# Selector matmuls of 104 rows, one mask matmul a head, and a convolution chunk shared by two engines

**Trace summary.** One profiled execution on the slowest core, in us unless ns is written; L12 is line 12 of the kernel. 1 busy time (PEld: TensorE's weight loads), 2 busy tenths in 40 slices (PEclk: granted clock), 3 DMA queues, 4 the chain that ended last, 5 costly groups with the idle time before them and its releaser, 6 DMA issues.

```text
span 1484.5 us, 18894 instructions
## 1 busy us (share of the span) xinstructions
PE 1441.7 (97%) x7406; PEld 1210.0 (82%) x7406; DVE 1138.4 (77%) x938; ACT 956.9 (64%) x844; POOL 83.8 (6%) x107
## 2 busy tenths in 40 slices
PE   7999999999999999999999999999999999999996
PEld 6977999988877788888878888878888888888774
DVE  5874545445655788888888898888888888889985
ACT  4434443433643677877787777787787777777773
POOL 7200000003001200000000000000000000001100
PEclk9999999999999999999999999999999999999998
DMA  9611555558533799999999999999999999999970
GB/s 276 213 58 57 158 183 171 192 185 320 211 114 114 270 413 401 375 394 377 377 359 379 383 368 379 390 348 387 376 360 405 375 367 388 375 384 372 399 267 30
DMA packets 156768, 443.57 MB, mean 299 GB/s; under 512 B 7840, under 2 KB 44920, under 8 KB 156680
## 3 DMA queue, kind: packets, MB, share of 16 engines
q1 hardware_dynamic: 152040, 425.47, 75.9%
q0 software_dynamic: 4496, 16.32, 2.8%
q10 hardware_dynamic: 144, 0.52, 0.1%
HBM read 427.02 MB, written 15.27 MB: 298 GB/s over the span
## 4 chain that ended last, share of the span: by engine, by line
PE 92%; DVE 3%; ACT 2%; issue 1%; DMA 0%; POOL 0%; DVEq 0%; POOLq 0%; SPq 0%; ACTq 0%
PE bank L1890 20%; PE bank L1873 13%; PE bank L1877 13%; PE bank L1876 13%; PE bank L1543 8%; PE bank L1545 8%; PE bank L1544 8%; PE bank L1902 2%; PE bank L1651 1%; DVE w_lo L1340 1%; DVE l_w L1037 1%; PE bank L1621 1%; ACT w_hi L927 1%; ACT l_w L757 1%; PE bank L1483 0%
## 5 line engine op out<-in xcount | busy, mean ns | idle before, releaser
L1340 DVE TENSOR_TENSOR w_lo<-ring,w_hi 128x2048 fp32r<-128x2048 f32 x336 | 767.7, 2290 | 116.2 <-ACT w_hi L927 116.1
L927 ACT ACTIVATE w_hi<-ring 128x2048 fp32r<-128x2048 f32 x336 | 644.1, 1918 | 134.9 <-PE bank L1873 84.5
L1873 PE MATMUL bank<-w_hi,x_hi 128*128 128x512 f32 x896 | 355.4, 397 | 3.8 <-issue 1.8
L1877 PE MATMUL bank<-w_hi,x_lo 128*128 128x512 f32 x896 | 349.5, 390 | 0.0
L1876 PE MATMUL bank<-w_lo,x_hi 128*128 128x512 f32 x896 | 348.8, 389 | 0.0
L1037 DVE TENSOR_TENSOR l_w<-ring,l_w 128x2048 fp32r<-128x2048 f32 x63 | 144.3, 2290 | 115.5 <-ACT l_w L757 115.5
L1873 PEld LDWEIGHTS bank<-w_hi,x_hi 128*128 128x128 f32 x896 | 168.3, 188 | 42.7 <-DVE w_lo L1340 5.5
L1877 PEld LDWEIGHTS bank<-w_hi,x_lo 128*128 128x128 f32 x896 | 168.1, 188 | 36.1
L1876 PEld LDWEIGHTS bank<-w_lo,x_hi 128*128 128x128 f32 x896 | 168.5, 188 | 32.9
L757 ACT ACTIVATE l_w<-ring 128x2048 fp32r<-128x2048 f32 x63 | 120.4, 1913 | 68.5 <-PE bank L1543 56.4
L1543 PE MATMUL bank<-n_hi,l_w 128*128 128x256 f32 x544 | 152.7, 281 | 2.1 <-DVE n_lo L1029 1.8
(11 more groups left out here) (311 smaller groups left out, 1312.9 us busy)
## 6 DMA issues: line engine op xcount, KB each, us to landing
ring<-in_l_e_gate_dram SPq DMA_DIRECT2D x56, 2048.0 KB, 9.9
ring<-in_l_e_up_dram SPq DMA_DIRECT2D x56, 2048.0 KB, 9.9
ring<-in_l_e_down_dram SPq DMA_DIRECT2D x56, 2048.0 KB, 10.2
ring<-in_l_w_in_dram SPq DMA_DIRECT2D x12, 1024.0 KB, 8.6
ring<-in_l_w_gate_dram SPq DMA_DIRECT2D x11, 1024.0 KB, 5.2
ring<-in_l_w_up_dram SPq DMA_DIRECT2D x11, 1024.0 KB, 7.7
ring<-in_l_w_in_dram SPq DMA_DIRECT2D x5, 2048.0 KB, 9.3
ring<-in_l_w_down_dram SPq DMA_DIRECT2D x5, 2048.0 KB, 7.7
```

The lines of the kernel that those rows point to most:

```text
L927: act.activation(split_view(w_hi, u), unit_view(s, u), ACT.Copy).then_inc(hi_ready, 1)
L1340: dve.tensor_tensor(split_view(w_lo, u), unit_view(s, u), split_view(w_hi, u).bitcast(F32), ALU.subtract).then_inc(lo_ready, 1)
L1873: last = pe.matmul(o, x_hi[:, k, :], w[0][:, kk, :], start=(k == 0), stop=False)
L1877: last = pe.matmul(o, x_lo[:, k, :], w[0][:, kk, :], start=False, stop=(k == KD - 1))
```

**Old kernel.**

| what | before |
|---|---|
| time, median of 3 runs | 1491.52 us (1489.98 to 1492.94) |
| the profiled execution: its time | 1486.26 us |
| its span | 1484.5 us |
| TensorE busy | 1441.7 us (97%) |
| VectorE busy | 1138.4 us (77%) |
| ScalarE busy | 956.9 us (64%) |
| GpSimd busy | 83.8 us (6%) |
| TensorE's share of the chain that ended last | 92% |

**Reference program.**

```python
# layer 0, attention: c is the running sum of the log forget gates
c = jnp.cumsum(log_f, axis=-1)
logits = jnp.einsum("bhqd,bhkd->bhqk", q_blk, k) * scale
logits = logits + (c_blk[..., :, None] - c[..., None, :])
logits = jnp.where(key_pos[None, :] <= q_pos[:, None], logits, -jnp.inf)
p = jax.nn.softmax(logits, axis=-1)
...
# layer 0, convolution module
u = a * jax.nn.sigmoid(gate)
u = causal_depthwise_conv(u, dw_w, dw_b)          # 31 taps, 512 channels
u = jax.nn.silu(layer_norm(u, cln_g, cln_b))
...
# layer 1, mLSTM: decay matrix of a chunk, with the running maximum as stabiliser
dmat = jnp.where(tri, bcum[..., :, None] - bcum[..., None, :] + ic[..., None, :], -jnp.inf)
w_intra = jnp.exp(d_c - m_t[..., None]) * jnp.einsum("bhld,bhsd->bhls", q_, k_)
```

**Change tried.** The high and low halves of the gate sums share one tensor: high in rows 0 to 7, low in rows 96 to 103, zeros between. The selector gets 104 rows with a second diagonal from row 96 on, so that one matmul adds both halves. The two masks of a head become one matmul that writes both diagonal blocks of the bank. Of the last channel chunk, taps 0 to 16 stay on TensorE, over heads 0 to 3, and taps 17 to 30 go to VectorE after the bias has been added; VectorE now has taps between the maxima of heads 0 to 5, and the layer norm begins at head 7.

```diff
@@ -89,6 +89,8 @@
     for half in range(2):
         front.append([(wide(l1_w_out, half * TILE, TILE), 0, TILE)])
     T_OUT0, T_PAIR = 5, 7
+    PE_TAPS = 17
+    VECTOR_TAPS = 4 * TAPS - PE_TAPS
     T_DOWN = T_PAIR + PAIRS
     T_U = T_DOWN + DOWNS
     T_V1, T_O1, T_QK1, T_OUT1 = T_U + 2, T_U + 4, T_U + 6, T_U + 7
@@ -97,6 +99,8 @@
 
 
 
+    LOW_ROWS = 96
+    HL = LOW_ROWS + H
     halves = [(t, h) for t in range(T_OUT0) for h in range(2)]
     N_OUT0 = len(halves)
     halves += [(T_OUT0 + t, h) for h in range(2) for t in range(2)]
@@ -150,11 +154,11 @@
         upper = sb("upper", [P, P])
         ones = sb("ones", [P, P])
         ch_mean = layers("ch_mean", [P, P])
-        mask_qk = layers("mask_qk", [P, P], BF16)
+        mask_qk = layers("mask_qk", [P, 2, P], BF16)
         sel0 = layers("sel0", [2 * H, H])
-        mask_kq = layers("mask_kq", [P, P], BF16)
+        mask_kq = layers("mask_kq", [P, 2, P], BF16)
         ident_b = layers("ident_b", [P, P], BF16)
-        neg_sel = layers("neg_sel", [H, H, P], F32R)
+        neg_sel = layers("neg_sel", [HL, H, P], F32R)
         slot_no = sb("slot_no", [P, CAP])
         pick_order = sb("pick_order", [P, TT, NE])
         row_base = sb("row_base", [P, TT, NE])
@@ -175,13 +179,11 @@
         bf0 = sb("bf0", [P, H])
         bif1 = sb("bif1", [P, 2 * H])
         small = sb("small", [P, 40, TT * H])
-        cT_hi = layers("cT_hi", [H, T], F32R)
-        cT_lo = layers("cT_lo", [H, T], F32R)
+        cT_split = layers("cT_split", [HL, T], F32R)
         diag = nc.alloc_sbuf_tensor_at("diag", [P, TAPS, P], F32, offset=arena_at - 4 * (KD * T + TT * D))
         aT = layers("aT", [H, T])
         GT = layers("GT", [H, T])
-        GT_hi = sb("GT_hi", [H, T], F32R)
-        GT_lo = sb("GT_lo", [H, T], F32R)
+        GT_split = sb("GT_split", [HL, T], F32R)
         ss = sb("ss", [P, 8, TT])
         cur = sb("cur", [P, TT])
         flag = sb("flag", [P, 2], I32)
@@ -618,8 +620,8 @@
                                pattern=[[-1, P]], channel_multiplier=1).then_inc(ident_ready, 1)
             pool.memset(minus_half[:, :], -0.5).then_inc(pool_chain, 1)
             pool.memset(upper[:, :], 1.0).then_inc(pool_chain, 1)
-            pool.memset(mask_qk[:, :], 0.0).then_inc(pool_chain, 1)
-            pool.memset(mask_kq[:, :], 0.0).then_inc(pool_chain, 1)
+            pool.memset(mask_qk[:, :, :], 0.0).then_inc(pool_chain, 1)
+            pool.memset(mask_kq[:, :, :], 0.0).then_inc(pool_chain, 1)
             pool.memset(neg_sel[:, :, :].bitcast(F32), 0.0).then_inc(pool_chain, 1)
             pool.memset(ones[:, :], 1.0).then_inc(pool_chain, 1)
             pool.memset(ch_mean[:, :], 1.0 / CC).then_inc(pool_chain, 1)
@@ -635,12 +637,17 @@
 
             pool.affine_select(out=upper[:, :], in_=upper[:, :], compare_op=ALU.is_ge, fill=0.0, base=0,
                                pattern=[[1, P]], channel_multiplier=-1).then_inc(const_ready, 1)
-            pool.affine_select(out=mask_qk[:, :], in_=mask_qk[:, :], compare_op=ALU.is_ge, fill=NEG, base=0,
-                               pattern=[[-1, P]], channel_multiplier=1).then_inc(const_ready, 1)
-            pool.affine_select(out=mask_kq[:, :], in_=mask_kq[:, :], compare_op=ALU.is_ge, fill=NEG, base=0,
-                               pattern=[[1, P]], channel_multiplier=-1).then_inc(const_ready, 1)
+            pool.affine_select(out=mask_qk[:, :, :], in_=mask_qk[:, :, :], compare_op=ALU.is_ge, fill=NEG, base=0,
+                               pattern=[[0, 2], [-1, P]], channel_multiplier=1).then_inc(const_ready, 1)
+            pool.affine_select(out=mask_kq[:, :, :], in_=mask_kq[:, :, :], compare_op=ALU.is_ge, fill=NEG, base=0,
+                               pattern=[[0, 2], [1, P]], channel_multiplier=-1).then_inc(const_ready, 1)
             pool.affine_select(out=neg_sel[:, :, :], in_=neg_sel[:, :, :], compare_op=ALU.not_equal, fill=-1.0,
-                               base=0, pattern=[[-1, H], [0, P]], channel_multiplier=1).then_inc(const_ready, 1)
+                               base=0, pattern=[[-1, H], [0, P]], channel_multiplier=1).then_inc(pool_chain, 1)
+            pool.memset(cT_split[:, :].bitcast(F32), 0.0).then_inc(pool_chain, 1)
+            pool.memset(GT_split[:, :].bitcast(F32), 0.0).then_inc(pool_chain, 1)
+            pool.wait_ge(pool_chain, 16)
+            pool.affine_select(out=neg_sel[:, :, :], in_=neg_sel[:, :, :], compare_op=ALU.not_equal, fill=-1.0,
+                               base=-LOW_ROWS, pattern=[[-1, H], [0, P]], channel_multiplier=1).then_inc(const_ready, 1)
             pool.affine_select(out=ident_b[:, :], in_=ident_b[:, :], compare_op=ALU.not_equal, fill=1.0, base=0,
                                pattern=[[-1, P]], channel_multiplier=1).then_inc(const_ready, 1)
 
@@ -653,7 +660,7 @@
 
             pool.wait_ge(prm_ready, 2)
             pool.wait_ge(xT_ready, 4)
-            for j in range(TAPS):
+            for j in range(PE_TAPS):
                 pool.tensor_scalar(diag[:, j, :], ident[:, :], dww[:, j * NC4 + NC4 - 1:j * NC4 + NC4], None,
                                    ALU.mult).then_inc(diag_ready, 1)
             rstd_of_norm(1)
@@ -805,11 +812,11 @@
                                accum_out=S3(6)[:, 1, h:h + 1]).then_inc(exp_ready, 1)
                 if h >= 1:
                     copy_turned(h - 1)
-                if h == 5:
+                if h == 4:
                     act.wait_ge(conv_pe, 1)
                     act.activation(conv[:, NC4 - 1, :], ps[4][:, 0:T], ACT.Identity,
                                    bias=prm[:, C_DWB + NC4 - 1:C_DWB + NC4]).then_inc(conv_biased, 1)
-                if h == 6:
+                if h == 7:
                     act.wait_ge(lnc_ready, 1)
                     act.activation(lnsq, lnc, ACT.Square).then_inc(lnsq_ready, 1)
             copy_turned(H - 1)
@@ -1080,6 +1087,10 @@
                 for n in range(first, last):
                     paired = n < 2 * TAPS
                     j, c = (n // 2, n % 2) if paired else (n - 2 * TAPS, 2)
+                    if n >= 3 * TAPS:
+                        j, c = n - 3 * TAPS + PE_TAPS, NC4 - 1
+                    if n == 3 * TAPS:
+                        dve.wait_ge(conv_biased, 1)
                     w = dww[:, j * NC4 + c:j * NC4 + c + 1]
                     if n in (0, 2 * TAPS):
                         dve.wait_ge(u_ready, 1 + c // 2)
@@ -1091,9 +1102,8 @@
                         dve.scalar_tensor_tensor(out=conv[:, c, :], in0=upad[:, c, j:j + T], scalar=w,
                                                  in1=conv[:, c, :], op0=ALU.mult, op1=ALU.add).then_inc(conv_tap, 1)
 
-            VECTOR_TAPS = 3 * TAPS
-            ATT_HEADS, LATE = 4, 8
-            EARLY = VECTOR_TAPS - ATT_HEADS * LATE
+            LATE = (8, 8, 8, 8, 7, 7)
+            EARLY = VECTOR_TAPS - sum(LATE)
             for n in range(N_OUT0):
                 lo(n + SPLITS - 1)
                 if n == 0:
@@ -1121,8 +1131,9 @@
                     dve.tensor_copy(S(7), ps[0][:, 16:16 + TT * H]).then_inc(cum_copied, 1)
                 if n == 8:
                     dve.wait_ge(cumT_ready, 1)
-                    link(dve.tensor_copy(cT_hi[:, :], ps[0][0:H, 64:64 + T]))
-                    dve.tensor_tensor(cT_lo[:, :], ps[0][0:H, 64:64 + T], cT_hi[:, :].bitcast(F32),
+                    dve.wait_ge(const_ready, 5)
+                    link(dve.tensor_copy(cT_split[0:H, :], ps[0][0:H, 64:64 + T]))
+                    dve.tensor_tensor(cT_split[LOW_ROWS:HL, :], ps[0][0:H, 64:64 + T], cT_split[0:H, :].bitcast(F32),
                                       ALU.subtract).then_inc(cT_ready, 1)
                 if n >= 1:
                     conv_taps(EARLY * (n - 1) // 9, EARLY * n // 9)
@@ -1137,9 +1148,9 @@
 
             for h in range(H):
                 fox_max(h)
-                if h < ATT_HEADS:
-                    conv_taps(EARLY + h * LATE, EARLY + (h + 1) * LATE)
-                if h == 6:
+                if h < len(LATE):
+                    conv_taps(EARLY + sum(LATE[:h]), EARLY + sum(LATE[:h + 1]))
+                if h == 7:
                     dve.wait_ge(conv_tap, VECTOR_TAPS)
                     dve.wait_ge(ln_mean, 1)
                     dve.tensor_tensor(lnc, conv, ps[3][:, 0:T].unsqueeze(1).broadcast_to([P, NC4, T]),
@@ -1238,8 +1249,8 @@
 
             dve.tensor_tensor_scan(GT[:, :], aT[:, :], aT[:, :], 0.0, ALU.max, ALU.max).then_inc(gT_ready, 1)
             dve.wait_ge(gT_ready, 1)
-            link(dve.tensor_copy(GT_hi[:, :], GT[:, :]))
-            dve.tensor_tensor(GT_lo[:, :], GT[:, :], GT_hi[:, :].bitcast(F32), ALU.subtract).then_inc(gtsplit_ready, 1)
+            link(dve.tensor_copy(GT_split[0:H, :], GT[:, :]))
+            dve.tensor_tensor(GT_split[LOW_ROWS:HL, :], GT[:, :], GT_split[0:H, :].bitcast(F32), ALU.subtract).then_inc(gtsplit_ready, 1)
             lo(N_OUT1)
             lo(N_OUT1 + 1)
             dve.wait_ge(gt_back, 1)
```

(35 more changed lines are left out.)

**Estimate beforehand.** The prediction took TensorE to bound the kernel where the change acts. Attention -4.5, mLSTM -2.1 and front +0.8 summed to -5.8 us, so 1485.7 us, between 1481.5 and 1490.5; faster 0.71, same 0.21, slower 0.08.

**Effect.** New time over old: 0.9936, so faster.

The changed kernel took 1480.11 us, the median of 8 runs, against 1490.59 us for the kernel before in 8 runs. One of the eight took 2886.97 us, nearly twice as long for a reason that isn't known, and stands in the median but not in the ratio. The ratio is 0.9936, with a 95% interval of 0.992 to 0.9953: 9.5 us faster, between 7.0 and 11.9. (The two medians lie 10.5 us apart.) The execution that was profiled after took 1479.54 us with a span of 1477.9 us, against a span of 1484.5 us before.

A forecast was written before the change was run, and what follows sets the result against it.

The forecast's parts named there:

- Each low-half selector matmul saves its 0.12 us, so the mLSTM loop gains 2.1 us: mLSTM loop: a 0.12 us matmul falls away twice a head, 1.9 us, all regained; with a little for masks, 2.1.
- The masks count for nothing: Masks of each head: the saved ones were counted at nothing, since the one that stays is twice as wide.
- All of what the mLSTM loop saves reaches the end: mLSTM loop: all of the 1.9 us saved was expected back, since the stages behind are bound by TensorE too.
- The attention stage gives back 4.5 of 8.1 us: Attention loop: of 8.1 us taken off TensorE, 4.5 come back, with VectorE setting the pace of heads 0 to 5.
- 14 taps off TensorE are worth their 6.2 us, less the stalls: Convolution in the attention stage: 14 two-pass taps free 6.2 us; stalls of 2 us at head 4, 1.5 us at layer norm.
- The front costs 0.8 us: Before the first norm's power: GpSimd's second selector pass, 1.09 us, and two more fills put 0.8 us on the path.
- The rival: the clock falls for whole loops and makes the kernel slower: TensorE waits for VectorE, its clock falls for whole loops, about 10 us more, giving 1495 us; chance of slower 0.08.

**Why the change gained more than was forecast.**

The forecast was 1485.7 us, 5.8 us faster, with a range from 1481.5 to 1490.5 us; measured were 1480.11 us and a gain of 9.5 us. The direction was right, the size too small, and the time lies below the range.

The main cause of the outcome is the number of rows of the selector matmuls (the partitions that a matmul sums over), not the number of matmuls. With the selector and its operands merely filled up with zeros from 8 to 104 rows, and every matmul, mask and tap left as it was, the kernel took 1479.42 us against 1489.69, a ratio of 0.9926 (0.99 to 0.9952), as fast as the whole change at 0.9936 (0.992 to 0.9953). In its trace the mLSTM stretch, 26.9 and 26.5 us in two executions of the kernel before, fell to 22.9 us, 4.0 of the 5.4 us that the whole change gained there. The merges brought it to 21.5 us, which the times don't show: with rows and merges, but no moved taps, the ratio was 0.9939 (0.9919 to 0.9959).

Equal times are not equal sums, though. With the rows alone TensorE's mean clock over an execution was also higher (0.992 to 0.995, against 0.985 to 0.993 in the kernel before); where both had 0.992, three runs, the rows were worth some 4 us (1481.58 us against 1485.09 and 1486.14). The changed kernel got its gain at 0.987 to 0.989. What it gained beyond the mLSTM lies in the attention loop, where rows, merges and the granted clock mix.

Step by step:

- **Each low-half selector matmul saves its 0.12 us, so the mLSTM loop gains 2.1 us. This is the term that was mis-sized: it measured 5.4 us** (26.9 to 21.5 us). The forecast took the price from the cheapest row, a selector that follows another of 8 rows. The dear ones were next to it in the chain: 0.31 us for the high-half selector of 256 columns that follows a product of 128 rows, 0.25 us for the one of 128 columns, 0.16 us for the 128-row mask behind an 8-row selector. With 104 rows the same matmuls take 0.12, 0.12 and 0.07 us. So a change from 128 rows to 8 cost 0.13 to 0.19 us and the way back 0.07 to 0.09, and each head had two of each: 0.5 us of the 1.76 us that the scores, selectors and masks of one head took. Without these costs the block took 1.28 us; the merges took it to 0.97. When the merged selector was cut to 40 rows the costs came back (0.31 us for the selector and 0.23 for the mask, a block of 1.25). The Trainium skill, in TensorEngine Tiling (Array Packing), section Key Properties, says that changing the tiling mode drains TensorE. The 40-row run agrees, with 0.19 us on the way in and 0.09 on the way back; that the change of rows is such a change of mode no run shows by itself.
- **The same term in two parts.** Up to the start of the last head, where the clock was 1.00 before and after, the mLSTM stretch fell by 3.5 us (20.8 to 17.3), which is still above the forecast of 2.1 for the whole. The other 1.9 us came from the last head and what follows it (6.1 to 4.2 us), at a clock of 0.50 before and 0.59 after: at that level the block of the head fell from 3.02 to 1.51 us.
- **The masks count for nothing.** Wrong for the same reason: two masks of 0.16 us became one of 0.14.
- **All of what the mLSTM loop saves reaches the end.** Not so: in the first seven heads 0.79 us a head (1.76 less 0.97) are 5.5 us, of which the 3.5 came back, because the chain then goes through ScalarE and VectorE from the first head on, where before it stayed on TensorE up to the seventh.
- **The attention stage gives back 4.5 of 8.1 us.** In the first pair of profiles it gave 2.6 (44.6 to 42.0 us). Against a second execution of the kernel before, whose loop took 47.7 us at a lower granted clock, it was 5.7. So 4.5 lies between the two, and neither confirms it. The pace was foreseen: VectorE sets it over heads 0 to 5, with a wait of 1.73 us for the bias where 2 were estimated.
- **14 taps off TensorE are worth their 6.2 us, less the stalls.** On top of the selectors they brought nothing that the times show: without them the kernel took 1479.89 us against 1489.69 (0.9939, 0.9919 to 0.9959), and in the trace its attention loop was 4.1 us shorter, 37.9 us. By themselves they gave 3.1 us (0.9979, 0.9964 to 0.9993). Why TensorE's relief isn't felt has two parts in the traces. One is the clock: with the taps on VectorE, TensorE waits (from 100 to 102 us it is busy for 0.96 of 2 us, with all taps on it throughout), its granted clock then falls to 0.50 from 102 to 112 us and 0.51 from 112 to 119, and the eight matmuls of the channel mean take 2.96 us. With matmuls of no use in these waits the clock was 1.00 and the loop 40.0 us instead of 42.0. The other is VectorE's pace: with all taps on TensorE, also at 1.00, the loop took 37.9 us, some 2 us less again.
- **The front costs 0.8 us.** It cost 1.1: the norm's power began at 8.33 us instead of 7.22.
- **The rival: the clock falls for whole loops and makes the kernel slower.** It did fall in the attention loop, earlier than before, at a cost of the 2.0 us just named, but the shorter selectors outweighed it. In the mLSTM it fell only at the last head, as in the kernel before. In the times the 2 us don't show: the ratio was 0.9937 (0.992 to 0.9954) with the extra matmuls.

What stays open: the exact share of the taps in the attention stage, since the loop varies by 3 us between two executions of the same kernel, as much as the share itself; and why the clock fell less often when only the rows were filled up. TensorE's waits aren't all that goes before a fall: in the kernel before it was busy for all of the 8 us from 104 to 112, and the clock fell all the same, to 0.58 from 112 to 119. Which of the mLSTM's gains VectorE's pace eats was read from the chain, not tried.

**What to carry to other kernels.**

Where matmuls of few rows stand between matmuls of 128, compare the duration of the same matmul behind different neighbours in the chain of waits before pricing its removal; filling its operands with zero rows may be worth as much as merging it. Moving work off the engine that bounds a stage pays only down to the pace of the next one, and TensorE's waits can cost clock as well. Before a few microseconds of a stage are explained, profile the same kernel twice.

**What the runs showed of the hardware.**

- The number of rows changed a matmul's time though its columns stayed the same: 256 columns took 0.31 us with 8 or 40 rows behind a matmul of 128, and 0.12 us with 104 rows. Behind a matmul of the same few rows it was 0.12 us for 256 columns (8 rows) and 0.06 us for 128 (40 rows).
- 64 rows count as a change too: in the attention loop, with all taps on TensorE, the 104-row selector takes 0.32 us for 256 columns behind a product of 64 rows, against 0.12 behind a product of 128 rows in the mLSTM. The changed kernel still changes between 64 and more rows four times a head in that loop; grouping the products of a head, to change rows less often, was not tried.
- Two executions of one kernel granted different clocks to the same matmuls: 4.33 us for the first twelve passes of the convolution in one (a clock of 0.83 from 80 to 90 us) and 2.65 in the other (1.00).
- Matmuls of no use, put where TensorE waited, kept its granted clock at 1.00 from 100 to 119 us, where it was 0.50 for most of that stretch without them.
- VectorE's scaling of 1024 columns in the first norm took 0.75 us, but 1.57 us while GpSimd made a pass of 1.10 us over the selector, and 1.52 us while GpSimd filled four tensors with zeros.
